# A transformer layer on eight cores: second norm's modulation on ScalarE, gate biases added on one partition by VectorE

## The diff under test

The second norm's scale and shift are applied by ScalarE while it reads the transposes out of PSUM, 16 instructions of 128 columns with scale and bias taken per partition, in place of four copies of 512 columns and 16 instructions of GpSimd. ScalarE makes quarters 0 and 1, their high parts, casts up to the second `w1` unit, and then makes quarters 2 and 3. TensorE's sum of the last shift group stands ahead of the first `w1` unit, and VectorE takes its columns after the first `w1` unit's low part. The gates' bias rows lie on partitions 0, 32, 64 and 96; VectorE adds each to one partition of `acc` after a gate group's first unit, and the matmuls that added them are gone. Left out of the diff here: the constant `ROW_STEP = 32`, and the semaphore `x1t_ok`, which is dropped.

```diff
--- before.py
+++ after.py
@@ -186,7 +189,7 @@
         x1_ss = sb("x1_ss", [P, DB])
         x1_stat = sb("x1_stat", [P, 3])
 
-        row_b = sb("row_b", [DB + OB, UW])
+        row_b = sb("row_b", [P, 2, UW])
 
 
         early = ExitStack()
@@ -358,19 +361,14 @@
                                                ones[:, 0:1], start=e == 0, stop=e == sums(g) - 1)
                     else:
                         bank = row_bank(g, h)
-                        if g == A_G1:
-                            pe.wait_ge(rows_in, 16)
-                        elif g == A_G1 + 1:
+                        if g == A_G1 + 1:
                             pe.wait_ge(qn_ok, KV)
-                        else:
+                        elif g > A_G1 + 1:
                             pe.wait_ge(row_taken, g - A_G1 if sec == G1 else DB)
                             pe.wait_ge(cols_taken, NADA - 1 if sec == G2 else DB)
-                        row = (DB if sec == G2 else 0) + q
-                        pick = ident[0:DB + OB, row:row + 1].broadcast_to([DB + OB, P])
                         for e in range(sums(g)):
-                            pe.matmul(ps[:, bank, :], ones[:, :], acc[:, g % 2, e, UW * h:UW * (h + 1)],
-                                      start=e == 0, stop=False)
-                        mm = pe.matmul(ps[:, bank, :], pick, row_b[:, :], start=False, stop=True)
+                            mm = pe.matmul(ps[:, bank, :], ones[:, :], acc[:, g % 2, e, UW * h:UW * (h + 1)],
+                                           start=e == 0, stop=e == sums(g) - 1)
                 mm.then_inc(ada_sum_ok, 1)
 
 
@@ -471,7 +469,6 @@
             for q in range(DB):
                 pe.wait_ge(x1n_ok, q + 1)
                 transposes(q, x1n[:, q, :]).then_inc(x1t_mm, 1)
-            upto(AT["w1", 0, 0] + 1)
             ada_sum(A_G2 - 1)
 
             def hidden_transposes(j):
@@ -511,7 +508,8 @@
             act.dma_start(xt[:, :, :], xt_in_d).then_inc(xt_in, 16)
             act.dma_start(rel_sb[:, :], rel_d).then_inc(aux_in, 16)
             act.dma_start(hot[:, :], hot_d).then_inc(aux_in, 16)
-            act.dma_start(row_b[:, :], rows_d).then_inc(rows_in, 16)
+            act.dma_start(row_b[0:P:ROW_STEP, 0, :], rows_d[0:DB, :]).then_inc(rows_in, 16)
+            act.dma_start(row_b[0:OB * ROW_STEP:ROW_STEP, 1, :], rows_d[DB:, :]).then_inc(rows_in, 16)
             act.wait_ge(cols_in, 16)
             act.activation(cond_t[:, 0, :], cols[:, C_C:C_C + KC], ACT.Exp, scale=-1.0).then_inc(cond_e, 1)
             act.wait_ge(xt_in, 16)
@@ -617,18 +615,27 @@
             act.wait_ge(x1_rs_ok, 1)
             for q in range(DB):
                 act.activation(x1n[:, q, :], x1[:, UW * q:UW * (q + 1)], ACT.Copy, scale=x1_stat[:, 2:3]).then_inc(x1n_ok, 1)
-            for q in range(DB):
+
+            def modulate_2(q):
                 act.wait_ge(x1t_mm, q + 1)
-                act.copy(xt[:, UK * q:UK * (q + 1), 0:TOK], ps[:, q, :].rearrange("p (k n) -> p k n", k=UK)).then_inc(
-                    x1t_ok, 1)
+                act.wait_ge(cols_taken, A_SH2 + q // 2 + 1)
+                shift = KC * COL_SEC[SH2] + UK * q
+                for k in range(UK):
+                    ins = act.activation(xt[:, UK * q + k, 0:TOK], ps[:, q, P * k:P * (k + 1)], ACT.Identity,
+                                         bias=mod[:, shift + k:shift + k + 1], scale=scale[:, 1, UK * q + k:UK * q + k + 1])
+                ins.then_inc(full2_ok, 1)
 
             def high_part_2(q):
                 act.wait_ge(full2_ok, q + 1)
                 act.copy(act_hi[:, UK * q:UK * (q + 1), 0:TOK], xt[:, UK * q:UK * (q + 1), 0:TOK]).then_inc(act2_hi_ok, 1)
 
+            modulate_2(0)
+            modulate_2(1)
             high_part_2(0)
             high_part_2(1)
-            upto(AT["w1", 0, 2] + 1)
+            upto(AT["w1", 0, 1] + 1)
+            modulate_2(2)
+            modulate_2(3)
             high_part_2(2)
             high_part_2(3)
 
@@ -679,6 +686,19 @@
                 dve.tensor_tensor(flat(w_lo[:, w % SPLIT_LO, part, :]), raw_of(n),
                                   flat(w_hi[:, w % SPLIT_HI, part, :]).bitcast(F32), ALU.subtract).then_inc(unit_done, 1)
 
+            row_biases = {g: [(h, q, sec == G2) for h, (sec, q) in enumerate(ADA[g]) if sec not in COL_SEC] for g in range(NADA)}
+            row_biases = {g: rows for g, rows in row_biases.items() if rows}
+
+            def add_row_biases(g):
+
+                for i, (h, q, second) in enumerate(row_biases[g]):
+                    at = acc[ROW_STEP * q:ROW_STEP * q + 1, g % 2, 0, UW * h:UW * (h + 1)]
+                    ins = dve.tensor_tensor(at, at, row_b[ROW_STEP * q:ROW_STEP * q + 1, int(second), :], ALU.add)
+                    if i < len(row_biases[g]) - 1:
+                        link(ins)
+                        linked()
+                ins.then_inc(acc_even, 1)
+
             def ada_unit(n):
 
                 _, g, u = STREAM[n]
@@ -690,6 +710,15 @@
                     dst, c = acc[:, g % 2, e, :], cond[:, AK * u + e:AK * u + e + 1]
                     if u == 0:
                         ins = dve.tensor_scalar(dst, src[:, e, :], c, None, ALU.mult)
+                        if g in row_biases:
+                            if e == 0:
+                                link(ins)
+                                continue
+                            ins.then_inc(unit_done, 1)
+                            dve.wait_ge(rows_in, 16 * 2)
+                            linked()
+                            add_row_biases(g)
+                            continue
                     else:
                         if e:
                             dve.wait_ge(unit_done, AT["ada", g, u - 1] + 1)
@@ -862,9 +891,9 @@
             upto(MLP_AT)
             low_norm_2(0)
             low_norm_2(1)
+            upto(AT["w1", 0, 0] + 1)
+            take_cols(A_G2 - 1)
             upto(AT["w1", 0, 1] + 1)
-            take_cols(A_G2 - 1)
-            upto(AT["w1", 0, 2] + 1)
             low_norm_2(2)
             low_norm_2(3)
 
@@ -903,16 +932,13 @@
             root(x_stat[:, 1, :], x_stat[:, 0, :], BANDS, x_rs_ok)
             pool.wait_ge(xn_ok, 1)
 
-            def modulate(which, q, width, ok):
-                sh = KC * COL_SEC[SH2 if which else SH1]
-                for k in range(UK * q, UK * (q + 1)):
-                    ins = pool.tensor_scalar(xt[:, k, 0:width], xt[:, k, 0:width], scale[:, which, k:k + 1],
-                                             mod[:, sh + k:sh + k + 1], ALU.mult, ALU.add)
-                ins.then_inc(ok, 1)
-
             for q in range(KQ):
                 pool.wait_ge(cols_taken, q + 1)
-                modulate(0, q, BT, full_ok)
+                shift = KC * COL_SEC[SH1]
+                for k in range(UK * q, UK * (q + 1)):
+                    ins = pool.tensor_scalar(xt[:, k, :], xt[:, k, :], scale[:, 0, k:k + 1],
+                                             mod[:, shift + k:shift + k + 1], ALU.mult, ALU.add)
+                ins.then_inc(full_ok, 1)
 
             pool.wait_ge(bias_taken, BAND // KEYS)
             pool.tensor_copy(bias[:, 0, :, CH:], bias[:, 1, :, CH:])
@@ -928,10 +954,6 @@
                 root(q_stat[:, v % 2, 2, :], q_stat[:, v % 2, 1, :], KV, q_rs_ok)
             pool.wait_ge(x1_ms_ok, 1)
             root(x1_stat[:, 2:3], x1_stat[:, 1:2], 1, x1_rs_ok)
-            for q in range(KQ):
-                pool.wait_ge(cols_taken, A_SH2 + q // 2 + 1)
-                pool.wait_ge(x1t_ok, q + 1)
-                modulate(1, q, TOK, full2_ok)
 
 
 def units(w, blocks, rows=UK):
```

## What the kernel has to compute

```python
cond = jax.nn.silu(c)
mod = cond @ ada_w[i] + ada_b[i]
sh1, sc1, g1, sh2, sc2, g2 = [t[:, None, :] for t in jnp.split(mod, 6, axis=-1)]
h = rmsnorm(x, ln1_g[i]) * (1.0 + sc1) + sh1
o = swa_sink_mixer(h, a_w_qkv[slot], a_q_norm[slot], a_k_norm[slot], a_sinks[slot], rel_bias)
x = x + g1 * (o @ w_o[i])
h = rmsnorm(x, ln2_g[i]) * (1.0 + sc2) + sh2
x = x + g2 * (jnp.square(jax.nn.relu(h @ mlp_w1[i])) @ mlp_w2[i])
```

## Where the time went without the edit

| what | value |
|---|---|
| time, median of 3 runs (lowest, highest) | 732.67 us (730.45, 733.28) |
| the profiled execution's own time | 734.9 us |
| its span, slowest core (core 1) | 733.1 us |
| spans of the other cores | 726.7 to 732.3 us |
| busy: PE, DVE, ACT, POOL | 85%, 76%, 45%, 8% |
| DMA: bytes, mean rate | 237.52 MB, 324 GB/s |
| the chain that ended last: PE, DMA, DVE, issue | 41%, 25%, 15%, 9% |
| mean granted TensorE clock of core 1 | 0.811 |

### One profiled run, no edit

How to read it: one execution, slowest core, us unless ns; L and a number is a source line. 1 busy time by engine, 2 the same in 40 slices (tenths; PEclk the granted TensorE clock), 3 DMA queues, 4 the chain that set the end, 5 groups by cost and what they waited for, 6 DMA issues and landing times.

```text
span 733.1 us, 6729 instructions; the slowest of 8 cores (726.7 to 733.1 us)
## 1 busy us (share of the span) xinstructions
PE 619.5 (85%) x2532; PEld 492.5 (67%) x2532; DVE 557.9 (76%) x425; ACT 329.4 (45%) x330; POOL 56.4 (8%) x49
## 2 busy tenths in 40 slices
PE   3589999998788757787744799999989899999997
PEld 3588878786566535554634587777757687877776
DVE  1895878887769997878696577888777777777566
ACT  3013131244443323333223466667666576757374
POOL 0020202041101000000034300000000000000000
PEclk9999676678678758776665679999999888888888
DMA  8999999999999999999999799999999999999970
GB/s 257 343 345 333 332 335 341 342 338 338 339 349 330 338 342 344 339 337 342 343 346 328 277 288 308 338 344 341 343 344 322 343 342 344 338 328 345 341 257 37
DMA packets 33260, 237.52 MB, mean 324 GB/s; under 512 B 3878, under 2 KB 3910, under 8 KB 4684
## 3 DMA queue, kind: packets, MB, share of 16 engines
q1 hardware_dynamic: 32976, 235.48, 94.6%
q10 hardware_dynamic: 252, 1.61, 0.9%
HBM read 236.56 MB, written 0.52 MB: 323 GB/s over the span
## 4 chain that ended last, share of the span: by engine, by line
PE 41%; DMA 25%; DVE 15%; issue 9%; ACT 7%; POOL 3%; POOLq 0%; ACTq 0%; SPq 0%; DVEq 0%
PE ps L328 11%; PE ps L329 11%; PE ps L334 11%; DMA raw<-in_wo 9%; DMA raw<-in_w 8%; DVE acc L698 6%; DVE w_lo L679 6%; ACT w_hi L506 5%; DMA raw<-in_ada 4%; PE ps L356 4%; DMA raw<-in_qkv 3%; POOL xt L909 3%; PE ps L403 2%; PE ps L415 1%; DVE acc L692 1%
## 5 line engine op out<-in xcount | busy, mean ns | idle before, releaser
L679 DVE TENSOR_TENSOR w_lo<-raw,w_hi 128x2048 fp32r<-128x2048 f32 (+1 forms) x138 | 310.1, 2260 | 128.6 <-ACT w_hi L506 111.7
L506 ACT CAST w_hi<-raw 128x2048 fp32r<-128x2048 f32 (+1 forms) x138 | 257.4, 1880 | 227.6 <-DMA raw<-in_qkv 108.3
L328 PE MATMUL ps<-w_hi,act_hi 128*128 128x512 f32 x448 | 204.7, 457 | 49.3 <-ACT w_hi L506 43.3
L329 PE MATMUL ps<-w_hi,act_lo 128*128 128x512 f32 x448 | 200.5, 447 | 0.0
L698 DVE SCALAR_TENSOR_TENSOR acc<-raw,cond,acc 128x1024 f32<-128x1024 f32 x154 | 189.6, 1281 | 6.7 <-DMA raw<-in_ada 5.4
L328 PEld LDWEIGHTS ps<-w_hi,act_hi 128*128 128x128 f32 x448 | 100.2, 224 | 81.6 <-issue 53.7
L334 PE MATMUL ps<-w_lo,act_hi 128*128 128x512 f32 x448 | 138.1, 439 | 6.7 <-DVE w_lo L679 6.1
L334 PEld LDWEIGHTS ps<-w_lo,act_hi 128*128 128x128 f32 x448 | 96.6, 220 | 34.7 <-DVE w_lo L679 14.8
L329 PEld LDWEIGHTS ps<-w_hi,act_lo 128*128 128x128 f32 x448 | 101.1, 226 | 20.5
L328 PE MATMUL ps<-w_hi,hid_hi 128*128 128x512 f32 x128 | 54.4, 425 | 0.2
L329 PE MATMUL ps<-w_hi,hid_lo 128*128 128x512 f32 x128 | 53.2, 415 | 0.0
(11 more groups left out here) (95 smaller groups left out, 284.7 us busy)
## 6 DMA issues: line engine op xcount, KB each, us to landing
raw<-in_w SPq DMA_DIRECT2D x94, 1024.0 KB, 13.0
raw<-in_ada SPq DMA_DIRECT2D x88, 1024.0 KB, 13.7
raw<-in_qkv SPq DMA_DIRECT2D x24, 1024.0 KB, 13.3
raw<-in_wo SPq DMA_DIRECT2D x16, 1024.0 KB, 14.3
raw<-in_w SPq DMA_DIRECT2D x4, 512.0 KB, 4.4
xt<-in_xt ACTq DMA_DIRECT2D x1, 1536.0 KB, 10.6
out_y<-y SPq DMA_DIRECT2D x2, 256.0 KB, 2.0
cols<-in_cols SPq DMA_DIRECT2D x1, 61.5 KB, 6.1
```

Of the source, the lines that this page charges most:

```text
L328: pe.matmul(ps[:, bank, :], hi[:, k, :], w_hi[:, w % SPLIT_HI, k, :], start=first and k == 0, stop=False)
L329: mm = pe.matmul(ps[:, bank, :], lo[:, k, :], w_hi[:, w % SPLIT_HI, k, :], start=False, stop=False)
L506: act.copy(flat(w_hi[:, w % SPLIT_HI, 0:chunks(m), :]), raw_of(m)).then_inc(hi_ok, 1)
L679: dve.tensor_tensor(flat(w_lo[:, w % SPLIT_LO, part, :]), raw_of(n), flat(w_hi[:, w % SPLIT_HI, part, :]).bitcast(F32), ALU.subtract).then ...
```

## Expected

The prediction took the weight stream to bound the kernel around the second norm, with TensorE starting late there; 6 us for the norm and zero for the biases gave 732.7 - 6 = 726.7 us, range 722.5 to 731.

## On the chip

The kernel now needs 0.59% less time.

The changed kernel took 728.86 us (median of 14; 727.41 to 733.35) beside 733.16 us for the kernel before on the same chip: ratio 0.9941, 95% interval 0.9928 to 0.9954, so about 4.3 us less. Timed again in the experiments, on another chip, it took 718.71 us beside 724.91: ratio 0.9925 (0.990 to 0.995). Ratios leave out disturbed executions and so can differ a little from the quotient of the medians. Chips differ by more than the change does (the kernel before took 733.2, 725.1, 724.9 and 723.8 us in the four sets of runs of this study), so only ratios from one set, and stretches of a trace, are compared.

The account below looks back on a forecast made before the run.

Parts of the forecast that it names:

- Around the second norm the stream loses 8.3 us, which later slices don't make up: Slices from 403 to 458 us move 277, 288 and 308 GB/s against 343: 8.3 us of transfer lost.
- VectorE, busy with ada units, and the shift sum are what w1 waits for once GpSimd is gone: first unit 3 us earlier, third 7: Ahead of w1: VectorE is busy to 389.3, the 2.2 us sum ends near 391.5; w1 starts 3 us earlier, third unit 7.
- TensorE's lead returns 6 of those 8.3 us: Behind the second norm: TensorE's 7 us lead returns at most the 8.3 us of lost transfer; 6 us counted.
- ScalarE's late work and VectorE's additions could hold the splits back, 737 us: Rival at the weight splits: late ScalarE work and VectorE's additions take back 6 us and 4 more, 737 us; slower 0.04.
- The bias matmuls and the additions in their place lie in stretches set by the stream and count zero: Gates: twelve bias matmuls of about 0.7 us go, VectorE gets six one-partition additions, mostly in stream-set stretches; zero counted.

Follow-up runs that it names:

- ScalarE's half alone: Against the kernel before: ScalarE scales and shifts the second norm out of PSUM, the last shift sum staying behind the first w1 unit; ratio 0.9990 (0.9957 to 1.0023).

## Afterwards

### Why the prediction was right in direction and size, and how much of that was luck

The gain has two causes of about the same size, and the prediction counted one of them. The first is the second norm, which no longer holds TensorE back while the ring of six weight buffers stands full. With the norm's part alone (modulation by ScalarE, last shift sum ahead of w1) the kernel took 720.63 us beside 723.77 (ratio 0.9961, 0.9946 to 0.9976). A first timing of the same kernel on another chip had shown none (0.9999, 0.9969 to 1.003); the two intervals overlap. The second cause is the two late bias rows, whose matmuls stood near the end, where TensorE is the limit. With the biases' part alone the kernel took 722.7 us beside 725.09 (0.9967, 0.9946 to 0.9987).

The stream's progress shows where each acts. From 130 to 160 MB of its 237.5 MB it crosses the norm and the first w1 units, and behind 230 MB comes the end. Traces were cut this way, one of each run, and the stretches are means over the cores unless a core is named.

- *Around the second norm the stream loses 8.3 us, which later slices don't make up.* Right as a mechanism, too large as a size. The slices of 277, 288 and 308 GB/s became 338, 334 and 337. But they were the slowest core's. On the chip where both were traced again, the stretch from 130 to 160 MB shrank by 2.6 us in the mean over the cores (91.0 to 88.4); by core it had been 87.2 to 94.7 us and is now 88.2 to 88.6, and on the slowest core of each kernel it went from 94.7 to 88.6. The time is that of the worst core, so it gains from the smaller spread too: over six executions before and four after, the slowest core's span fell by 5.6 us and the mean over the cores by 4.1.
- *VectorE, busy with ada units, and the shift sum are what w1 waits for once GpSimd is gone: first unit 3 us earlier, third 7.* Right on the path and on the third unit, too large on the first. From the end of VectorE's last ada addition the first unit came after 3.5 us instead of 5.1, the third after 10.8 instead of 18.7: 1.6 and 7.9 us earlier on the slowest cores, 0.5 and 6.2 in the mean over the cores. TensorE's sum took 3.6 us and not 2.2; the granted clock between 380 and 400 us was 0.52 there, mostly the lower level of 1.2 GHz, behind a stretch in which TensorE had idled for 9.7 us. That it could stand ahead of w1 cost little, since the w1 weights were themselves only just landing.
- *TensorE's lead returns 6 of those 8.3 us.* This term was too large: the norm's part alone gave 3.1 us in the time (723.77 to 720.63), and on the other chip nothing clear.
- *ScalarE's late work and VectorE's additions could hold the splits back, 737 us.* No: eight instructions of ScalarE took 2.9 us, and its next cast waited for the stream (0.66 us), as its first w1 cast had (7.06 us).
- *The bias matmuls and the additions in their place lie in stretches set by the stream and count zero.* This step failed, twice, with opposite signs. The two late rows stand some 50 us ahead of the end, where TensorE has no gap (19.86 us busy of 20) and works off the units that the ring still holds when the stream ends. Their matmuls took 2.2 us. From 230 MB to the end it took 36.3 us in the kernel before and 36.9 with the norm's part alone, both with these matmuls; without them it took 33.7 in the changed kernel and 33.6 with the biases' part alone (one trace each, on three chips, none of them with a granted clock of 0.81 there). The four early rows went to VectorE, three of them into 60 us of which it is busy for 58.5 and in which the next weight requests wait for it: the stream went down from 337 to 326 GB/s there, and 130 MB were reached at 388.3 us instead of 386.1. With only the late rows on VectorE it was 386.0 again, at 718.35 us against 718.71, a difference in time too small for the intervals.

So the size came out partly by luck. The norm was forecast at 6 us and gave 3.1 alone, the biases were forecast at nothing and gave 2.4 alone; 5.5 together is near the forecast 6, near the 4.3 us of the first pair and near the 5.4 us on another chip (0.75% of 724.91), though neither term was near its own.

In the first pair of profiles the end looked even better: 43.3 us from 230 MB on before, 34.7 after. The kernel before then ran at a granted clock of 0.81 on all cores for much of the last 150 us, the changed one at 0.96 or more. On the other chip neither had such a stretch there, and the ratio was 0.9925 all the same; the gain doesn't come from the clock. Whether the change makes such stretches rarer can't be told from one profile each. Nor is it settled why the changed kernel's stream was slow in its first profile: 392.3 us to 130 MB, 5.9 us more than before, of which the early additions explain about 2.

A rule would have given the additions' price: the Trainium skill (VectorE: DVE Perf Modes, "The TRN2 errata — SBUF-src ops pay a fixed extra latency per instruction") has a fp32 two-tensor addition of N elements per partition take (N+151)/0.96 ns, in which the number of partitions doesn't occur; 691 ns for 512. The trace agrees: 0.68 us for an addition on one partition of 512, 0.69 us for a subtraction on 128 partitions of 512.

### What to carry to other kernels

Work taken off an engine is worth what that engine's stretch is worth, and a stretch can change hands within one kernel: moving four rows' biases off TensorE at 230 to 310 us gave nothing that shows in the time, moving two rows' at 670 us gave 2 to 3 us, because there the engine works off a backlog. In a kernel fed by a stream, place moved work by that map, and put it on an engine that has room there: here the late rows belonged on VectorE, and the early ones could stay where they were. Split the span by bytes streamed and look at the spread between cores: a stall that is 3 us in the mean was 6 us on the core that set the time. And check a forecast's parts one by one: two parts that are each off can make a sum that looks right.

### What the runs showed of the hardware

A granted clock of 0.81, between the levels of 1.2 and 2.4 GHz, comes on pairs of cores, and late in the kernel in long stretches: cores 2 and 3 alone for 159 us from 428 us in the run with the biases' part alone, cores 4 and 5 for 148 us from 410 us and cores 2 and 3 from 679 us in the first run with the norm's part alone. Where it covers the end it costs there about 3 us (40.0 on core 2 against 36.8 on core 1 from 230 MB on), and more with ScalarE's half alone (41.0 to 43.3 us on the four cores that had it, 35.2 to 37.4 on the others). The Trainium skill (TensorE: Matmul & The Clock Gate, "Seeing it yourself") tells of a limiter to 13/16 of the clock that takes a whole die of four cores; 13/16 is 0.81 and agrees, but here two cores of a die had it while the other two ran at 0.96 to 1.00, so the measurement differs on the whole die.
